# Reordered steps in a two-block transformer kernel: the begin, the first attention's end, a layer's entry, latent heads, norms and the conv network's end

### What is the reference?

```
u = x @ w_up
u = conv3(u) + conv_b          # causal, one filter per channel
a, g = split(u)
x = layer_norm(alpha * x + (a * silu(g)) @ w_down)
```

### What was edited?

It moves steps within the engines' lists; nothing that the reference computes is added or left out. SP loads the first gain, second in its queue, and the second tile of x goes behind the first gate panel. B's norm runs on VectorE between units of the first attention (its squares go to a free part of `XT`), with the root on ScalarE; the rounds of taking eights come one step later. Branch A is turned and half multiplied in the last steps of the attention, in PSUM banks 0 to 3 with the turned blocks in bank 5; the other half, C's turn and B's first turn follow, then C. GpSimd's loads behind the attention wait for the last unit alone. In a layer ScalarE copies the turned latents ahead of the last columns, and the first half of a latent product when that half is done (`latent_rows`). The norms read the variance from the aggregate. In the conv network the sums of hidden rows come behind the addition that frees PSUM. Declarations of the three new semaphores are left out below.

```diff
@@ -112,6 +112,8 @@
         return 4
+    if B_O <= b < B_Y:
+        return 5 - b % 2
@@ -233,6 +235,7 @@
 U1, U2 = len(UNITS_1), len(UNITS_2) + len(UNITS_X)
+LAST_B, LAST_A = (max(j for j, x in enumerate(UNITS_1) if x["kind"] == k) for k in "BA")
@@ -434,7 +438,7 @@
-            dmas = [1, 1, 1, 2, 2, 2, 2]
+            dmas = [0, 1, 1, 2, 2, 2, 2]
@@ -534,8 +538,9 @@
             x_tile(0)
+            gain = a["ffn1_norm"][0]
+            sp.dma_start(GB[:, 0, :], bass.AP(gain.tensor, gain.offset, [[0, P], [1, D]])).then_inc(first_norm_in, 16)
             sp.dma_start(idf[:, :], a["c_ident"]).then_inc(ident_in, 16)
-            x_tile(1)
@@ -561,6 +566,7 @@
                         sp.dma_start(*gate).then_inc(first_gate_in, 16)
+                        x_tile(1)
@@ -648,7 +654,6 @@
-            pool.dma_start(GB[:, 0, :], every(a["ffn1_norm"][0])).then_inc(g_in, 16)
@@ -722,9 +727,8 @@
             pool.drain()
-            pool.wait_ge(rows_ready, 6)
+            pool.wait_ge(unit_done, U1)
             pool.dma_start(GB[:, 0, :], every(a["ffn2_norm"][0])).then_inc(g_in, 16)
-            pool.wait_ge(unit_done, U1)
@@ -787,6 +791,8 @@
                                       ring[:, n % RING, c:c + width], start=(k == 0), stop=(k == kk - 1))
+                    if j == 0:
+                        last.then_inc(latent_rows, 1)
@@ -1306,23 +1312,32 @@
             pe.wait_ge(pads_zero, 4)
-            attend(UNITS_1, 0, None, {**{1 + piece: late_gate_piece(piece) for piece in range(8)}, 12: late_gate_out})
...
-            pe.wait_ge(unit_done, U1)
-            turn_branch(B_O, (0, 1))
-            turn_branch(B_O + 1, (6, 7))
-            pe.wait_ge(turned_out, B_O + 2)
-            for h in range(2):
+            def turn_branch_a():
+                pe.wait_ge(unit_done, LAST_A + 1)
+                pe.wait_ge(probs_out, U1 - 2)
+                turn_branch(B_O, (0, 1))
+
+            def branch_a(h):
+                pe.wait_ge(turned_out, B_O + 1)
+                pe.wait_ge(logits_ready, U1 - 1 + h)
...
                     last = branch_product(P_BRA, "a", i, h, 2, XT[:, 0:2, :])
-            last.then_inc(panel_done, 1)
+                return last
+
+            attend(UNITS_1, 0, None, {**{1 + piece: late_gate_piece(piece) for piece in range(8)}, 12: late_gate_out,
+                                      U1: turn_branch_a, U1 + 1: lambda: branch_a(0)})
+            branch_a(1).then_inc(panel_done, 1)
+            pe.wait_ge(unit_done, U1)
+            turn_branch(B_O + 1, (6, 7))
+            pe.wait_ge(rows_ready, 6)
+            turn_branch(B_O + 2, (2, 3))
+            pe.wait_ge(turned_out, B_O + 2)
...
             last.then_inc(branch_done, 1)
-            pe.wait_ge(rows_ready, 6)
-            turn_branch(B_O + 2, (2, 3))
@@ -1607,9 +1622,12 @@
-            def evacuate(n, g, dst, width, l=None):
-
-                act.wait_ge(panel_done, at(n + 1, N_LAYER, l))
+            def evacuate(n, j, g, dst, width, l=None):
+
+                if j == 0:
+                    act.wait_ge(latent_rows, at({L_UQ: 1, L_UKV: 2}[n], 2, l))
+                else:
+                    act.wait_ge(panel_done, at(n + 1, N_LAYER, l))
@@ -1721,10 +1739,8 @@
             nc.scalar.preload_act_table_set(logs_and_exps)
-            attend(UNITS_1, 0, None, {9: late_gate_out})
-            batch_out(B_O, XT[:, 0:2, :])
+            attend(UNITS_1, 0, None, {9: late_gate_out, LAST_B + 8: lambda: rstd(7, 8), U1: lambda: batch_out(B_O, XT[:, 0:2, :])})
             batch_out(B_O + 1, XT[:, 6:8, :])
-            rstd(7, 8)
@@ -1750,12 +1766,12 @@
                 rstd(14, 4, l)
-                last_columns(L_WIN + 3, H_WIN + 3, lambda t: P2[:, t, 1536:N_LIN], N_LIN - 1536, lambda i: bank(6 + i), l)
...
                     batch_out(E_CW + j, CWT[:, 2 * j:2 * j + 2, :].rearrange("p a b -> p (a b)"), P, l)
+                last_columns(L_WIN + 3, H_WIN + 3, lambda t: P2[:, t, 1536:N_LIN], N_LIN - 1536, lambda i: bank(6 + i), l)
@@ -1763,14 +1779,14 @@
                 for j in range(2):
-                    evacuate(L_UQ, H_UQ + j, lambda t: QM[:, t, 384 * j:384 * j + 384], 384, l)
+                    evacuate(L_UQ, j, H_UQ + j, lambda t: QM[:, t, 384 * j:384 * j + 384], 384, l)
...
                 for j in range(2):
-                    evacuate(L_UKV, H_UKV + j, lambda t: KV[:, t, 512 * j:512 * j + 512], 512, l)
+                    evacuate(L_UKV, j, H_UKV + j, lambda t: KV[:, t, 512 * j:512 * j + 512], 512, l)
@@ -1864,10 +1880,10 @@
-            def rstd(k, n, eps, scale, l=None, meanwhile=None):
+            def rstd(k, n, eps, scale, l=None, meanwhile=None, var=VR):
...
                 dr()
-                v.tensor_scalar(VR[:, 0:n], VR[:, 0:n], scale, eps, ALU.mult, ALU.add).then_inc(var_ready, 1)
+                v.tensor_scalar(VR[:, 0:n], var[:, 0:n], scale, eps, ALU.mult, ALU.add).then_inc(var_ready, 1)
@@ -1880,7 +1896,10 @@
                     rstd(k + i, 1, RMS_EPS, 1.0 / D, None, meanwhile if i == 0 else None)
-                    dve.wait_ge(g_in, gain_value(gain_k))
+                    if gain_k == 0:
+                        dve.wait_ge(first_norm_in, 16)
+                    else:
+                        dve.wait_ge(g_in, gain_value(gain_k))
@@ -1897,9 +1916,7 @@
                     v.bn_aggr(ag, bn)
-                    dr()
-                    v.tensor_copy(VR[:, 0:1], ag[:, 1:2])
-                    rstd(k + i, 1, LN_EPS, 1.0, l, meanwhile if i == 0 else None)
+                    rstd(k + i, 1, LN_EPS, 1.0, l, meanwhile if i == 0 else None, ag[:, 1:2])
@@ -1916,9 +1933,7 @@
                 v.bn_aggr(ag, bn)
-                dr()
-                v.tensor_copy(VR[:, 0:1], ag[:, 1:2])
-                rstd(10 + i, 1, LN_EPS, 1.0)
+                rstd(10 + i, 1, LN_EPS, 1.0, var=ag[:, 1:2])
@@ -2409,18 +2424,31 @@
                 selected(1)
-            attend(UNITS_1, 0, None, {**{j: lambda: take_eights(1, 1) for j in (8, 9, 10)}, 11: take_last})
-
             ob = O1[:, :, 256:768]
-            v.tensor_tensor(SCR[:, 0:1024].rearrange("p (i c) -> p i c", i=TT), ob, ob, ALU.mult)
-            dr()
-            v.tensor_reduce(VR[:, 0:8], SCR[:, 0:1024].rearrange("p (a b) -> p a b", b=P), AX.X, ALU.add)
-            rstd(7, 8, RMS_EPS, 1.0 / P)
-            for i in range(TT):
-                for h in range(4):
-                    x = ob[:, i, h * P:(h + 1) * P]
-                    last = v.scalar_tensor_tensor(x, x, RS[:, 4 * i + h:4 * i + h + 1], bo_gain, ALU.mult, ALU.mult)
-                last.then_inc(rows_ready, 1)
+            squares = XT[:, 4:8, :].rearrange("p k t -> p (k t)")
+
+            def square_b():
+                dve.wait_ge(panel_done, P_WIN + 16)
+                dr()
+                v.tensor_tensor(squares.rearrange("p (i c) -> p i c", i=TT), ob, ob, ALU.mult)
+                dr()
+
+            def variance_b():
+                v.tensor_reduce(VR[:, 0:8], squares.rearrange("p (a b) -> p a b", b=P), AX.X, ALU.add)
+                dr()
+                v.tensor_scalar(VR[:, 0:8], VR[:, 0:8], 1.0 / P, RMS_EPS, ALU.mult, ALU.add).then_inc(var_ready, 1)
+
+            def norm_b(i):
+                def norm():
+                    dve.wait_ge(rstd_ready, 8)
+                    for h in range(4):
+                        x = ob[:, i, h * P:(h + 1) * P]
+                        last = v.scalar_tensor_tensor(x, x, RS[:, 4 * i + h:4 * i + h + 1], bo_gain, ALU.mult, ALU.mult)
+                    last.then_inc(rows_ready, 1)
+                return norm
+
+            attend(UNITS_1, 0, None, {**{j: lambda: take_eights(1, 1) for j in (9, 10, 11)}, 12: take_last,
+                                      LAST_B + 6: square_b, LAST_B + 7: variance_b, LAST_B + 9: norm_b(0), LAST_B + 10: norm_b(1)})
@@ -2636,10 +2664,10 @@
                         hidden_rows_of(j - 1)
-                        if j % 2 == 0:
-                            hidden_sums_of(j - 2, None, 2)
...
                     combine_fourths()
+                    if j and j % 2 == 0:
+                        hidden_sums_of(j - 2, None, 2)
...
                     else:
```

More of the change, by code:

```diff
@@ L380, in two_blocks_kernel @@
         panel_done = sem("panel_done")
+        latent_rows = sem("latent_rows")
         share_done = sem("share_done")
@@ L427, in two_blocks_kernel @@
         branch_done, branch_used = sem("branch_done"), sem("branch_used")
-        ident_in, first_gate_in = sem("ident_in"), sem("first_gate_in")
+        ident_in, first_gate_in, first_norm_in = sem("ident_in"), sem("first_gate_in"), sem("first_norm_in")
         c_in, g_in, d_out, h_in, s_in = (sem(x) for x in (
```

### What does the profiler show before the change?

How to read it: one execution, slowest core, us unless ns; L and a number is a source line. 1 busy time by engine, 2 the same in 40 slices (tenths; PEclk the granted TensorE clock), 3 DMA queues, 4 the chain that set the end, 5 groups by cost and what they waited for, 6 DMA issues and landing times.

```text
span 1761.3 us, 22700 instructions
## 1 busy us (share of the span) xinstructions
PE 1700.9 (97%) x8658; PEld 1293.0 (73%) x8658; DVE 1215.2 (69%) x2242; ACT 356.5 (20%) x888; POOL 202.8 (12%) x133
## 2 busy tenths in 40 slices
PE   7999999999899999999999999999999999999997
PEld 5887478877747886486784969984668767699953
DVE  6776377976777786651376688995814576689985
ACT  1111000034411111102271212220012530222210
POOL 1221211121021121211001000002110000000020
PEclk9999999999899999999999999999999999999999
DMA  9644454523166454346413435453447205165440
GB/s 320 212 163 144 164 187 153 183 73 144 49 224 209 150 191 146 125 146 189 169 49 137 138 120 192 151 185 119 164 110 237 96 1 215 59 214 183 157 155 24
DMA packets 163082, 266.15 MB, mean 151 GB/s; under 512 B 4073, under 2 KB 106261, under 8 KB 162847
## 3 DMA queue, kind: packets, MB, share of 16 engines
q1 hardware_dynamic: 157470, 248.18, 42.0%
q0 software_dynamic: 4768, 15.48, 2.6%
q10 hardware_dynamic: 736, 1.05, 0.3%
HBM read 262.56 MB, written 1.08 MB: 150 GB/s over the span
## 4 chain that ended last, share of the span: by engine, by line
PE 73%; DVE 17%; DVEq 5%; issue 2%; ACT 2%; DMA 1%; SPq 1%; ACTq 0%
PE psum L842 15%; PE psum L1006 12%; PE psum L900 10%; PE psum L803 6%; PE psum L958 4%; PE psum L1208 3%; PE psum L1404 3%; PE psum L1447 3%; PE psum L1127 3%; PE psum L1161 3%; DVE work L2621 3%; PE psum L1057 2%; DVE ring L2035 2%; PE psum L788 2%; PE psum L1045 2%
## 5 line engine op out<-in xcount | busy, mean ns | idle before, releaser
L666 POOL TENSOR_TENSOR work<-ring,work 128x1024 f32<-128x1024 f32 (+1 forms) x57 | 141.5, 2482 | 801.1 <-DVE work L2039 801.1
L2031 DVE TENSOR_TENSOR work<-ring 128x1024 f32<-128x1024 f32 (+1 forms) x100 | 121.4, 1214 | 91.9 <-PE psum L1006 80.9
L1006 PE MATMUL psum<-ring,work 128*128 128x512 f32 x352 | 162.7, 598 | 3.7 <-DVE work L2583 3.7
L2035 DVE TENSOR_TENSOR ring<-ring 128x1024 f32<-128x1024 f32 (+1 forms) x102 | 125.6, 1231 | 7.9 <-issue 0.4
L1006 PEld LDWEIGHTS psum<-ring,work 128*128 128x128 f32 x352 | 66.8, 191 | 85.9 <-issue 80.4
L2039 DVE TENSOR_TENSOR work<-ring 128x1024 f32<-128x1024 f32 (+1 forms) x100 | 120.4, 1204 | 8.9 <-issue 1.7
L1006 PE MATMUL psum<-work 128*128 128x512 f32 x264 | 122.5, 592 | 0.0
L958 PE MATMUL psum<-x_t,work 128*128 128x128 f32 x832 | 101.4, 275 | 0.0
L958 PE MATMUL psum<-work,ring 128*128 128x128 f32 x832 | 101.4, 275 | 0.0
L958 PE MATMUL psum<-x_t,ring 128*128 128x128 f32 x832 | 97.4, 275 | 2.4 <-ACT x_t L1509 2.4
L958 PEld LDWEIGHTS psum<-x_t,ring 128*128 128x128 f32 x832 | 95.0, 192 | 3.3 <-issue 3.3
(11 more groups left out here) (279 smaller groups left out, 2915.3 us busy)
## 6 DMA issues: line engine op xcount, KB each, us to landing
ring<-in_ffn_w_up_dram SPq DMA_DIRECT2D x66, 1024.0 KB, 8.0
ring<-in_w_in_dram SPq DMA_DIRECT2D x21, 2048.0 KB, 7.9
ring<-in_ffn_w_down_dram SPq DMA_DIRECT2D x20, 2048.0 KB, 7.7
ring<-in_ffn_w_gate_dram SPq DMA_DIRECT2D x22, 1024.0 KB, 5.5
ring<-in_xa_wkv_dram SPq DMA_DIRECT2D x8, 2048.0 KB, 7.9
ring<-in_w_out_dram SPq DMA_DIRECT2D x6, 2048.0 KB, 8.5
ring<-in_xa_wq_dram SPq DMA_DIRECT2D x4, 2048.0 KB, 7.9
ring<-in_xa_wo_dram SPq DMA_DIRECT2D x4, 2048.0 KB, 11.4
```

The lines of the kernel that those rows point to most:

```text
L666: nc.gpsimd.tensor_tensor(t4, quarters(n, chunks, pitch)[2], t2, ALU.subtract).then_inc(fourth_ready, 1)
L1006: last = mm(sums[p], acts[p][:, q, :], rhs[:, i, :], start=(q == 0), stop=(q == KF // 2 - 1))
L2031: v.tensor_tensor(t3, b22, b12, ALU.subtract)
L2035: v.tensor_tensor(b12, b12, b11, ALU.subtract)
```

### How long did it take before?

| | before |
|---|---|
| median of 3 runs | 1763.74 us (1762.16 to 1767.42) |
| the profiled execution's own time | 1763.07 us |
| its span, first to last instruction | 1761.3 us |
| TensorE busy | 1700.9 us, 97% |
| VectorE busy | 1215.2 us, 69% |
| ScalarE busy | 356.5 us, 20% |
| GpSimd busy | 202.8 us, 12% |
| mean granted TensorE clock, of full speed | 0.993 |
| loads from HBM | 262.56 MB |

### What happened to the run time?

New time over old: 0.9919, so faster.

| | before | after |
|---|---|---|
| median | 1764.15 us, four runs | 1749.92 us, four runs (1749.24 to 1751.01) |
| ratio to before | | 0.9919 (95% interval 0.9907 to 0.9931) |
| the profiled execution's own time | 1763.07 us | 1750.31 us |
| its span | 1761.3 us | 1748.5 us |

Faster by 0.8%; 1752.7 was predicted. The profiled executions differ by 12.8 us, and these have to be found. First the page's first part, which answers to the earlier trace rows: TensorE is busy for 3.7 us less with the same 8658 instructions, so not all that went was waiting; some of it was work that now runs at a higher clock.

The account below looks back on a forecast made before the run. TensorE, busy 97% of the span, was taken as the bound, leaving some 60 us and low-clock time to win. Terms -1.9 - 1.1 - 2.0 - 2.3 - 4.8 + 1.7 = -10.4 took 1763.07 to 1752.7 us; 8-in-10 range 1747 to 1760.

Parts of the forecast that it names:

- the first rival: First attention's end and begin: the clock does not fall at all; -13.8 us, 1749.3 us; chance 0.2.
- the likeliest case: Whole kernel: the forecast itself, -10.4 us to 1752.7 us, own range 1750 to 1755; chance 0.45.
- A: First attention and branches: reordered norm and branch work wins 3.6 us at full clock, less a 1.76 us fall; -1.9 us.
- F: Begin: second panel comes no sooner, so nothing won there; longer pause before it loses the clock; +1.7 us.
- C: Latent heads, two layers: copying each half when done removes waits of 0.17 and 0.82 us; -2.0 us.
- ends: Bounds given for A: -3.6 us at full clock, +0.8 us with the present 8.9 us of half-clock work kept.
- The slower rival: First attention: VectorE becomes the bound, TensorE pauses each step and the clock stays down; +5.9 us, 1769.0 us; chance 0.06.
- E: Conv network's end, two layers: 3.0 us of waits go, and the clock fall behind the longer wait; -4.8 us.
- B: Layer entry, two layers: turned latents copied ahead of the last columns, everything behind 0.55 us earlier; -1.1 us.
- D: Layer norms: a copy and a drain go, 0.23 us per tile, both tiles in five norms; -2.3 us.

Follow-up runs that it names:

- conv_back: The changed kernel with the sums of hidden rows at the conv network's end again ahead of the last combining; 1757.45 us (ratio 0.9955).
- small_back: The changed kernel with the norms' variance copy and drain back, and the last columns' copy again ahead of the turned latents at layer entry; 1752.07 us (0.9933).
- begin_back: The changed kernel with the old begin: first gain by GpSimd's queue, second tile of x ahead of the gate panel; 1753.42 us (0.9942).
- latent_back: The changed kernel with both halves of a latent product copied only when the whole product is done; 1752.85 us (0.9934).

### Why was the prediction right?

The total held (1750 in a range of 1747 to 1760), but the profiled execution shows the first rival, "the clock does not fall at all" (1749.3), at the two places that it speaks of, and not the likeliest case. That the sum came within 2.8 us is in part luck: A, F and C were worth 2.0, 1.6 and 0.8 us more than taken, and a fall that was not in the sum took 1.5 back.

- **A**, taken at -1.9, measured -3.9. The step that failed is the fall of 1.76 us: it was priced from an estimated pause of 2 us, and the trace shows two pauses of 0.65 and 1.11. The delay that it took for the norm was right: ScalarE's exponentials of the last unit start at 474.01 us where it was 472.38. Under full clock the sum gave -3.6. In the nine profiles with the whole new order it fell twice (conv_back, small_back). What I had as ends, "at full clock" and "present half-clock work kept", was the whole of the effect: A's order moves no work off the path, it breaks up the pauses (1.38, 0.81 and 0.69 us) that cost the clock. The slower rival's premise came true (VectorE is busy for 14.94 of 17.2 us from 457 to 474.2, where it was 11.44), its consequence did not: TensorE kept 1.00 through many short waits.
- **F**, taken at +1.7, measured +0.07 in the profile. The fall that I forecast did come in seven of nine profiles with the new begin and an unfilled pause; that this one has none is luck. The step that failed is "nothing is won there": it let the second panel come when it came before, since the bytes ahead of it are the same, but SP issues its load earlier (9.60 us where it was 10.66) and it lands at 20.80 to 22.06 us where it was 21.99 to 23.05. begin_back puts the new begin's worth at 1.7 to 1.8 us with a like fall and at nothing without one.
- **E**, -4.8, measured -4.35: 1.65 + 1.00 of waits for 3.0, since 0.36 us of wait is left in the second layer where I took none; the fall's 1.70 as taken. That the fall belonged to the longer wait was wrong: conv_back had it in the other layer.
- **C**, -2.0, measured -2.78: under-sized by the printed idle times, as latent_back shows.
- **B**, -1.1, measured -1.28: 0.26 us of wait left against 0.35.
- **D**, -2.3, measured -2.07: in the first norm only one tile counted; its first wait is 0.33 us where 0.20 was.
- **Not in the sum**: +1.54 among the memory keys, where falls come and go from one execution to the next. The prediction has each fall right after TensorE had stood idle; the kernel before already had one here (0.80 from 832.1 to 840.7 us) with no idle time, and its windows left that out.

In all, 2.6 (E) + 2.8 + 1.3 + 2.1 = 8.8 us came from waits, and 3.9 + 1.7 - 1.5 = 4.1 us from the clock. That is one pair of profiles, but the other runs bear it out. The mean granted clock of a run says how much it can have lost at most: one minus the clock, times the span. On average this is 13.1 us in the 46 runs of the kernel before that were timed beside the experiments and 7.9 in the eight of the changed kernel, 5.3 us less, and the mean times (1764.4 and 1750.3) differ by 14.1: 8.8 us are left for the waits.

The Trainium skill (TensorE: Matmul & The Clock Gate, section "Part 1: The HAM clock gate (the "warmup" mystery)") says that the monitor which sets TensorE's clock runs freely and does not start with the kernel, so that the point of a change differs between executions. The pairs of rows above (1.11 us with 3.70 and with 5.40; 2.96 and 2.97 with 3.72 and 5.41) agree with that; that the phase of the monitor is what differed was not tried.

### What carries over to other kernels?

Where TensorE is the bound, look for half clock before looking for idle time: a pause of 1 to 3 us can cost 1.7 us or more beside itself, and a few needless matmuls in it did as much as a rearranged schedule (468.4 to 464.3 us, against 464.5). Check each gain on an undone part at equal clock, from start to start of the same instructions; a single profile can be off by several falls of 1.7 us. Price a fall as a chance, not as a rule of the pause's length.

### What was not expected of the hardware?

- The clock fell in stretches without any idle time: at the end of 32 matmuls of 30 columns (3.65 us), or behind them, TensorE went to half clock in 12 of 22 layers.
- Adding seven needless products, 3.6 us of work by the trace, made a kernel 4 us faster (1752.3 to 1748.3).
- A pause of 2.41 us kept the clock and one of 1.11 lost it; the seven pauses of 3.27 us and more in front of a product all lost it.
- The issue of a load of 48 KB held up SP's queue for 5.9 to 6.6 us in one order of the begin and for 3.0 to 4.0 in the other.
